# Activation transfers on the ScalarE queue, and every second weight load through a staging buffer

### What does this kernel compute?

```python
def _mixer(h, p, lam_init, rope, ctx):
    (q_a, kv_a, k_pe, dq, dk, dv, gq, gk, gv, u, gate_in, merge_in) = jnp.split(h @ p['w_in'], points, axis=-1)
    ...
    o_a = _sweep_query_blocks(...)          # latent attention, 8 heads
    o_b = _sweep_query_blocks(diff_block, (dq,))   # differential attention
    o_c = _sweep_query_blocks(...)          # grouped-query attention
    y_f, hf_last = _ssm_direction(ug, s0_f, ...)   # scan forwards
    y_b, hb_last = _ssm_direction(jnp.flip(ug, axis=1), s0_b, ...)
    o_d = y * jax.nn.sigmoid(y @ p['ssm_glu_w'] + p['ssm_glu_b'])
    br = jnp.stack([o_a, o_b, o_c, o_d], axis=2) * jax.nn.silu(gate_in.reshape(b, t, N_BRANCH, BRANCH_WIDTH))
    br = jnp.einsum('btnw,nwd->btnd', br, p['w_branch_out'])
    merged = jnp.sum(jax.nn.sigmoid(merge_in.reshape(b, t, N_BRANCH, D_MODEL)) * br, axis=2)
    out = merged @ p['w_out']
```

### Which lines change?

Every transfer of activations, tables and scratch in stages A, B, S and C is issued on ScalarE (`AQ = 'act'`) instead of SyncE. In stages A and C the weight loads are counted; every second one goes, as float32, through one of two staging buffers by the SyncE queue, and ScalarE or VectorE, in turn, casts it to bfloat16. The others, and those of fewer than 128 columns, stay as they were. The ring of temporaries `tmpf` shrinks from 20 to 16, and the arena grows from 64 to 66 pages.

```diff
-    tmpf = Ring([sb([128, 512], F32, 'tmpf') for _ in range(20)])
+    tmpf = Ring([sb([128, 512], F32, 'tmpf') for _ in range(16)])
...
-    ARENA_WORDS = 64 * PAGE
+    ARENA_WORDS = 66 * PAGE
...
+    AQ = 'act'
...
+        wstage = Ring([arena.alloc([128, 8, 512], F32) for _ in range(2)])
+        lw = [0]
+
         def load_w(src2d, rows, c0, ncols):
             wb = wring.next()
             kk = rows // 128
             src = src2d[:, c0:c0 + ncols].rearrange("(k p) c -> p k c", p=128)
-            P.op('pool', lambda e: e.dma_start(out=wb[:, 0:kk, 0:ncols], in_=src), writes=[wb], dma=True)
+            lw[0] += 1
+            if lw[0] % 2 == 0 or ncols < 128:
+                P.op('pool', lambda e: e.dma_start(out=wb[:, 0:kk, 0:ncols], in_=src), writes=[wb], dma=True)
+            else:
+                ws = wstage.next()
+                P.op('sp', lambda e: e.dma_start(out=ws[:, 0:kk, 0:ncols], in_=src), writes=[ws], dma=True)
+                if (lw[0] // 2) % 2 == 0:
+                    P.op('act', lambda e: e.activation(out=wb[:, 0:kk, 0:ncols], in_=ws[:, 0:kk, 0:ncols], func=AF.Copy),
+                         reads=[ws], writes=[wb])
+                else:
+                    P.op('dve', lambda e: e.tensor_copy(out=wb[:, 0:kk, 0:ncols], in_=ws[:, 0:kk, 0:ncols]),
+                         reads=[ws], writes=[wb])
             return wb
...
         def store(dst, src_buf, src_ap, wkeys):
-            P.op('sp', lambda e: e.dma_start(out=dst, in_=src_ap), reads=[src_buf], writes=wkeys, dma=True)
+            P.op(AQ, lambda e: e.dma_start(out=dst, in_=src_ap), reads=[src_buf], writes=wkeys, dma=True)
...
-                    P.op('sp', lambda e, xt=xt, r0=r0: e.dma_start(out=xt[:, :], in_=u.xin[r0:r0 + 128, :]),
+                    P.op(AQ, lambda e, xt=xt, r0=r0: e.dma_start(out=xt[:, :], in_=u.xin[r0:r0 + 128, :]),
                          writes=[xt], dma=True)
...
-            P.op('sp', lambda e: e.dma_start(out=kT[:, 0:nkt4, :], in_=scr[kname][:, :, 0:S]), reads=[kname],
+            P.op(AQ, lambda e: e.dma_start(out=kT[:, 0:nkt4, :], in_=scr[kname][:, :, 0:S]), reads=[kname],
                  writes=[kT], dma=True)
...
-                P.op('sp', lambda e, t0=t0: e.dma_start(out=hT[:], in_=u.hTs[:, :, t0:t0 + 512]), reads=[('hT', u.i)],
+                P.op(AQ, lambda e, t0=t0: e.dma_start(out=hT[:], in_=u.hTs[:, :, t0:t0 + 512]), reads=[('hT', u.i)],
                      writes=[hT], dma=True)
```

More of the change, by code:

```diff
@@ L482, in out_tokmajor @@
                 transpose_to(sg[:, 0:nfeat], sg, src_ap[:, tt * 128:(tt + 1) * 128], src_buf, nfeat, 128)
-                P.op('sp', lambda e, sg=sg, tt=tt: e.dma_start(out=dst_rows(tt), in_=sg[:, 0:nfeat]),
+                P.op(AQ, lambda e, sg=sg, tt=tt: e.dma_start(out=dst_rows(tt), in_=sg[:, 0:nfeat]),
                      reads=[sg], dma=True)
@@ L498, in mla_kv_expand @@
                 r0 = kc0 + tt * 128
-                P.op('sp', lambda e, sg2=sg2, r0=r0: e.dma_start(out=scr['v_m'][r0:r0 + 128, :], in_=sg2[:, 0, :]),
+                P.op(AQ, lambda e, sg2=sg2, r0=r0: e.dma_start(out=scr['v_m'][r0:r0 + 128, :], in_=sg2[:, 0, :]),
                      reads=[sg2], writes=['v_m'], dma=True)
@@ L505, in cache_T @@
                     xt = xtok.next()
-                    P.op('sp', lambda e, xt=xt, tt=tt: e.dma_start(out=xt[:, 0:nfeat],
+                    P.op(AQ, lambda e, xt=xt, tt=tt: e.dma_start(out=xt[:, 0:nfeat],
                                                                    in_=src[tt * 128:(tt + 1) * 128, :]),
@@ L527, in stage_A_unit @@
                     out=sg[:, :, 0:w], in_=I[name][l].rearrange("(t p) c -> p t c", p=128)), writes=[sg], dma=True)
-                P.op('sp', lambda e, sg=sg, dst=dst, w=w: e.dma_start(
+                P.op(AQ, lambda e, sg=sg, dst=dst, w=w: e.dma_start(
                     out=scr[dst][0:512, :].rearrange("(t p) c -> p t c", p=128), in_=sg[:, :, 0:w]),
@@ L538, in prelude_own @@
                 acopy(hT[:, k, :], hT, hown[:, k, :], hown)
-            P.op('sp', lambda e: e.dma_start(out=u.xo[:], in_=xown[:]), reads=[xown], writes=[('xo', u.i)], dma=True)
-            P.op('sp', lambda e: e.dma_start(out=u.hTo[:], in_=hown[:]), reads=[hown], writes=[('hTo', u.i)], dma=True)
-            P.op('sp', lambda e: e.dma_start(out=rope64[:], in_=I['rope64o'].rearrange("a p t -> p a t")),
+            P.op(AQ, lambda e: e.dma_start(out=u.xo[:], in_=xown[:]), reads=[xown], writes=[('xo', u.i)], dma=True)
+            P.op(AQ, lambda e: e.dma_start(out=u.hTo[:], in_=hown[:]), reads=[hown], writes=[('hTo', u.i)], dma=True)
+            P.op(AQ, lambda e: e.dma_start(out=rope64[:], in_=I['rope64o'].rearrange("a p t -> p a t")),
                  writes=[rope64], dma=True)
-            P.op('sp', lambda e: e.dma_start(out=rope32[:], in_=I['rope32o'].rearrange("a p t -> p a t")),
+            P.op(AQ, lambda e: e.dma_start(out=rope32[:], in_=I['rope32o'].rearrange("a p t -> p a t")),
                  writes=[rope32], dma=True)
@@ L554, in prelude @@
                         transpose_to(xT[:, k, tt * 128:(tt + 1) * 128], xT, xt[:, k * 128:(k + 1) * 128], xt, 128, 128)
-                P.op('sp', lambda e, t0=t0: e.dma_start(out=u.xres[:, :, t0:t0 + 512], in_=xT[:]),
+                P.op(AQ, lambda e, t0=t0: e.dma_start(out=u.xres[:, :, t0:t0 + 512], in_=xT[:]),
                      reads=[xT], writes=[('xres', u.i)], dma=True)
             else:
-                P.op('sp', lambda e, t0=t0: e.dma_start(out=xT[:], in_=u.xres[:, :, t0:t0 + 512]),
+                P.op(AQ, lambda e, t0=t0: e.dma_start(out=xT[:], in_=u.xres[:, :, t0:t0 + 512]),
                      reads=[('xres', u.i)], writes=[xT], dma=True)
@@ L594, in prelude @@
             if u.sample:
-                P.op('sp', lambda e, t0=t0: e.dma_start(
+                P.op(AQ, lambda e, t0=t0: e.dma_start(
                     out=rope64[:], in_=I['rope64'][:, :, t0:t0 + 512].rearrange("a p t -> p a t")),
                     writes=[rope64], dma=True)
-                P.op('sp', lambda e, t0=t0: e.dma_start(
+                P.op(AQ, lambda e, t0=t0: e.dma_start(
                     out=rope32[:], in_=I['rope32'][:, :, t0:t0 + 512].rearrange("a p t -> p a t")),
@@ L747, in tm_cols @@
                         vcopy(sg[:, 0:ncols], sg, ps[:, 0:ncols], ps)
-                        P.op('sp', lambda e, sg=sg, tt=tt: e.dma_start(out=outrows(tt), in_=sg[:, 0:ncols]),
+                        P.op(AQ, lambda e, sg=sg, tt=tt: e.dma_start(out=outrows(tt), in_=sg[:, 0:ncols]),
                              reads=[sg], dma=True)
@@ L752, in tm_cols @@
                         acopy(sgb[:, 0, 0:ncols], sgb, ps[:, 0:ncols], ps)
-                    P.op('sp', lambda e, sgb=sgb, r0=r0: e.dma_start(out=dst_scr[r0:r0 + 128, :],
+                    P.op(AQ, lambda e, sgb=sgb, r0=r0: e.dma_start(out=dst_scr[r0:r0 + 128, :],
                                                                      in_=sgb[:, 0, 0:ncols]),
@@ L790, in load_ctx @@
         def load_ctx(kname, vname, vw, nkt4):
-            P.op('sp', lambda e: e.dma_start(out=kT[:, 0:nkt4, :], in_=scr[kname][:, :, 0:S]), reads=[kname],
+            P.op(AQ, lambda e: e.dma_start(out=kT[:, 0:nkt4, :], in_=scr[kname][:, :, 0:S]), reads=[kname],
                  writes=[kT], dma=True)
-            P.op('sp', lambda e: e.dma_start(out=vv[:, :, 0:vw],
+            P.op(AQ, lambda e: e.dma_start(out=vv[:, :, 0:vw],
                                              in_=scr[vname][0:S, :].rearrange("(t p) c -> p t c", p=128)),
@@ L838, in attention @@
         load_ctx('k_mn', 'v_m', 512, 4)
-        P.op('sp', lambda e: e.dma_start(out=kpe[:, :], in_=scr['k_mp'][:, 0:S]), reads=['k_mp'], writes=[kpe], dma=True)
+        P.op(AQ, lambda e: e.dma_start(out=kpe[:, :], in_=scr['k_mp'][:, 0:S]), reads=['k_mp'], writes=[kpe], dma=True)
         for b in range(nq):
             t0 = b * 512
-            P.op('sp', lambda e: e.dma_start(out=qT[:], in_=scr['q_mn'][:, :, t0:t0 + 512]), reads=['q_mn'],
+            P.op(AQ, lambda e: e.dma_start(out=qT[:], in_=scr['q_mn'][:, :, t0:t0 + 512]), reads=['q_mn'],
                  writes=[qT], dma=True)
-            P.op('sp', lambda e: e.dma_start(out=qpe[:], in_=scr['q_mp'][:, :, t0:t0 + 512]),
+            P.op(AQ, lambda e: e.dma_start(out=qpe[:], in_=scr['q_mp'][:, :, t0:t0 + 512]),
                  reads=['q_mp'], writes=[qpe], dma=True)
@@ L866, in attention @@
             run_heads(heads)
-            P.op('sp', lambda e: e.dma_start(out=u.oTs[:, 0:4, t0:t0 + 512], in_=og[:]),
+            P.op(AQ, lambda e: e.dma_start(out=u.oTs[:, 0:4, t0:t0 + 512], in_=og[:]),
                  reads=[og], writes=[('oT', u.i)], dma=True)
@@ L872, in attention @@
             t0 = b * 512
-            P.op('sp', lambda e: e.dma_start(out=qT[:], in_=scr['q_d'][:, :, t0:t0 + 512]), reads=['q_d'],
```

(41 more changed lines are left out.)

### Where does the old version spend its time?

How to read it: one execution, slowest core, us unless ns; L and a number is a source line. 1 busy time by engine, 2 the same in 40 slices (tenths; PEclk the granted TensorE clock), 3 DMA queues, 4 the chain that set the end, 5 groups by cost and what they waited for, 6 DMA issues and landing times.

```text
span 17256.2 us, 102279 instructions; the slowest of 8 cores (17223.8 to 17256.2 us)
## 1 busy us (share of the span) xinstructions
PE 8139.9 (47%) x21582; PEld 2198.7 (13%) x21582; DVE 6964.3 (40%) x9490; ACT 3641.6 (21%) x6989; POOL 3884.5 (23%) x3023
## 2 busy tenths in 40 slices
PE   5445899888885111111155555534982111111355
PEld 3112111111111000000012213111110000000122
DVE  2322001111111788888811110332014888888511
ACT  2223222333332111111111111322231111111111
POOL 0011000000000444454412221001002445444321
PEclk8567555555555555555567776656555555555576
DMA  3244100000000000000044444235000000000243
GB/s 87 67 96 92 32 6 3 15 5 3 9 5 4 2 2 0 2 0 2 0 91 80 83 90 96 68 75 104 15 7 6 0 2 0 2 2 0 45 76 75
DMA packets 547400, 584.18 MB, mean 34 GB/s; under 512 B 110768, under 2 KB 507504, under 8 KB 540912
## 3 DMA queue, kind: packets, MB, share of 16 engines
q0 software_dynamic: 307056, 285.14, 10.8%
q1 hardware_dynamic: 239744, 292.51, 5.3%
HBM read 714.12 MB, written 135.99 MB: 49 GB/s over the span
## 4 chain that ended last, share of the span: by engine, by line
PE 40%; DVE 27%; DMA 13%; issue 11%; ACT 5%; POOL 2%; DVEq 1%; SPq 1%; ACTq 0%; POOLq 0%
PE ps L154 40%; DVE tmpf L154 13%; DVE arena L154 9%; DMA arena<-w_in 7%; DVE tmpb L154 4%; ACT tmpf L154 4%; DMA arena<-w_in_sw 1%; POOL tmpf L154 1%; ACT arena L154 1%; DMA arena<-ssm_b 1%; DVEq L151 1%; POOL arena L154 1%; DMA arena<-w_mod 1%; ACT tmpb L154 1%; SPq L154 0%
## 5 line engine op out<-in xcount | busy, mean ns | idle before, releaser
L154 PE MATMUL ps<-arena 128*128 128x512 bf16 (+4 forms) x16296 | 6348.9, 501 | 2778.3 <-DMA arena<-w_in 1061.0
L154 PE MATMUL ps<-tmpb,arena 128*128 128x512 bf16 x768 | 449.1, 585 | 4997.1 <-DVE tmpb L154 4997.1
L154 PEld LDWEIGHTS ps<-arena 128*128 128x128 bf16 (+2 forms) x16296 | 1723.4, 108 | 8092.9 <-issue 7431.0
L154 DVE RECIPROCAL tmpf<-ps 64x256 f32<-64x256 f32 (+3 forms) x312 | 739.3, 2370 | 4278.7 <-PE ps L154 4273.9
L154 ACT ACTIVATE arena<-ps 128x512 bf16<-128x512 f32 (+3 forms) x3190 | 1661.2, 530 | 3569.2 <-PE ps L154 3498.4
L154 POOL TENSOR_TENSOR tmpf<-tmpf,arena 128x512 f32<-128x512 f32 (+2 forms) x1152 | 1529.4, 1355 | 3065.8 <-ACT tmpf L154 2042.4
L154 ACT ACTIVATE tmpf<-ps 128x512 f32<-128x512 f32 (+2 forms) x1678 | 943.1, 589 | 5546.3 <-PE ps L154 5429.6
L154 POOL TENSOR_TENSOR tmpf<-arena 128x256 f32<-128x256 f32 (+1 forms) x1024 | 1492.5, 1488 | 1195.0 <-DVE arena L154 1195.0
L154 PE MATMUL ps<-arena,ones 128*128 128x512 bf16 (+1 forms) x2784 | 1681.6, 604 | 0.0
L154 DVE TENSOR_TENSOR tmpf<-tmpf,arena 128x512 f32<-128x512 f32 (+2 forms) x1152 | 997.3, 896 | 370.1 <-ACT tmpf L154 363.7
L154 DVE TENSOR_TENSOR arena<-tmpf 128x512 f32<-128x512 f32 (+2 forms) x1072 | 915.7, 888 | 143.8 <-ACT tmpf L154 43.8
(11 more groups left out here) (88 smaller groups left out, 3021.8 us busy)
## 6 DMA issues: line engine op xcount, KB each, us to landing
arena<-w_in POOLq DMA_DIRECT2D x162, 1024.0 KB, 9.7
arena<-w_bo POOLq DMA_DIRECT2D x72, 512.0 KB, 5.5
arena<-xres SPq DMA_DIRECT2D x14, 2048.0 KB, 14.9
xres<-arena SPq DMA_DIRECT2D x12, 2048.0 KB, 9.0
s_oT<-stageb SPq DMA_DIRECT2D x39, 512.0 KB, 3.1
arena<-w_in_sw POOLq DMA_DIRECT2D x18, 1024.0 KB, 15.7
arena<-w_out POOLq DMA_DIRECT2D x18, 1024.0 KB, 11.1
arena<-s_oT SPq DMA_DIRECT2D x8, 2048.0 KB, 17.1
```

What stands on the lines that cost most here:

```text
L154: ins = getattr(e, nm)(*a, **kw)
```

### How long did it take before?

| | |
|---|---|
| time, median of 2 runs | 17275.1 us (17256.85 to 17293.35) |
| the profiled execution: its own time, its span | 17258.03 us, 17256.2 us |
| TensorE matmul busy | 8139.9 us (47%) |
| VectorE busy | 6964.3 us (40%) |
| ScalarE busy | 3641.6 us (21%) |
| GpSimd busy | 3884.5 us (23%) |
| GpSimd's transfers (q0) | 285.14 MB |
| the other engines' transfers (q1) | 292.51 MB |

### Did it help?

The edit cost 1.5% of the run time.

The kernel after the change took 17563.32 us (median; 17531.85 to 17604.85), the kernel before it 17292.42 us in the same sessions. The ratio is 1.0146 (95% interval 1.0115 to 1.0177): 250 to 270 us slower, where 220 us faster had been forecast.

The account below looks back on a forecast made before the run. TensorE was taken to wait for just-in-time weight loads in stages A and C, about 1,400 us of the chain. 500 us off, less 130 and 150 us, gave net about 220 us: 17,060 us, range 16,750 to 17,380.

Parts of the forecast that it names:

- 220 us faster: Whole kernel: net gain after losses, 17,060 us predicted; faster by over 2%: 0.30, within 2%: 0.58.
- 500 us off by the staged loads: Stages A and C: every second weight load on SyncE's queue, running ahead, shortens TensorE's waits; 70 and 430 us together.
- 430 us: Staged loads standing alone, about 27 in C and 70 in A: a 9 us wait becomes a cast, 4 to 5 us each.
- 70 us of it for 1 us per pair in stage C: Stage C: w_bo leaves the exposed load, but the next staged load overlaps w_in; 1 us per pair, 72 pairs.
- 130 us for lost prefetch: Stage A token loads and cache loads lose prefetch in ScalarE's program order: 50 loads at 2 to 3 us.
- 150 us for waiting stores and the smaller ring in the scans: Waiting stores, and 16 instead of 20 temporaries in the scan stage, add perhaps 150 us.
- A slower end: Scans: smaller ring stops GpSimd and ScalarE running ahead of VectorE; 10% of stage, about 17,700 us; slower by over 2%: 0.12.

### Why was the prediction wrong?

**The main cause of the measured outcome.** The gain that was forecast did not come, and the loss did. Staging every second weight load took 702 us off TensorE's waits for weights in stages A and C (core 0), but TensorE then waited 742 us more for what ScalarE and VectorE write, where the casts are. What is left is the cost of moving the activation transfers to ScalarE's queue. With these transfers moved and all weight loads left as they were, the kernel took 17512.32 us, 1.0141 times the kernel before it (17263.28 us beside it); the whole change is at 1.0146. In ScalarE's program order the loads are issued late, and evictions stand behind stores that wait. Three parts of this were measured. Putting the token and cache loads alone back on SyncE brought the changed kernel to 17364.22 us, 101 us above the kernel before; a part of that is a gain, since TensorE then waited less for tokens (26 us in stage A of layer 0) than before the change (70 us). Letting stores to one scratch tensor go without waiting for each other brought it to 17467.69 us, 204 us above. Moving only the token and cache loads in the kernel before cost a factor of 1.0045. These don't add up to one sum, since the waits hide each other; how the rest divides among the other transfers stays open.

**500 us off by the staged loads: the step that failed.** Of this sum 430 us came from 97 loads, 27 in stage C and 70 in stage A, at each of which a wait of about 9 us was to give way to a cast of up to 5 us. The cast's price was about right, the wait was not: its 9 us was read from one pair of loads in stage C and carried over to stage A. Before the change, TensorE's waits for weights in both stages A were 446.6 us over some 125 loads, 3.6 us each, less than the cast that was to replace them. Staging took 4.2 us off these waits for each of the 59 loads staged there (not 70), and 4.9 us of waiting for the casts came instead. In the two stages C the waits for weights fell by 456 us and those for the casts rose by 454. So nothing was left: 17512.32 us without the staged loads, 17563.32 us with them, at nearly the same ratio to the kernel before.

That the cast cost 4.9 us agrees with the forecast only by luck. Running, it took 3.62 us on ScalarE and 2.29 on VectorE for 4,096 columns; the rest is its place. The scheduler puts it right in front of the matmuls that use it, so it starts only after the evictions of the group before. In one block TensorE waited 21.50 us for a cast of 3.62 us, which stood behind four evictions and seven stores. With no cast in stage A, that stage was 51 and 67 us shorter in the two layers, and half of the cast waits turned into waits for the loads.

**70 us of it for 1 us per pair in stage C.** A pair is a load of w_bo and one of w_in. The forecast was that little would be gained, since the next staged w_bo would start while w_in is under way; one pair's two waits were 12.16 us before and 12.33 after. The reason holds in part: with 7/8 of w_bo's bytes left out, the wait for w_in fell by 1.1 us per pair. The other part was missed: TensorE waits 3.00 us for the cast of w_bo, which itself takes 1.22 us and stands behind the pair before. The Trainium skill (DMA: Bandwidth & Descriptors, section "Issuing engines are not separate DMA queues") says that transfers of all issuing engines run on the same 16 transfer engines and interleave, and that a second issuer saves only issue time. This pair agrees, with 12.33 us against 12.16.

**130 us for lost prefetch.** The mechanism was right: a token load is issued only after the transposes of the tile before have been evicted, and TensorE waits 4 to 6 us for each. Moved alone these loads cost 50 us of stage A; in the whole change TensorE's waits for tokens and caches in stage A of layer 0 rose from 113.8 to 208.9 us.

**150 us for waiting stores and the smaller ring in the scans.** The ring was over-priced: the scans grew by 4 to 6 us each. The stores cost in stage A instead, because each waits for the landing of the one before to the same tensor, which was overlooked; this was worth some 50 to 95 us. That the two losses of 130 and 150 us add up close to the 249 us measured with the transfers moved alone is in part luck. A slower end was named as possible, with the smaller ring in the scans as its cause, and that one did not happen.

### What carries over to other kernels?

Under a scheduler like this one, a transfer issued on an engine that computes holds up the work behind it for all that it waits for, and ordering stores by whole tensors turns each store into a wait for the last one's landing; on a queue of transfers alone that delays only the transfers behind it. Before a wait is priced, read it in the stage where it is to be saved: 9 us in one pair of stage C, 3.6 us a load in stage A. A load that lands earlier is worth only as much as the step behind it can be started earlier: look for the place of that step, here a cast, in its engine's order, and not only at its duration. Before a queue is split, ask which loads could run ahead on the queue that is left: here the token loads, left on SyncE without the stores, brought the changed kernel from 17563.32 to 17364.22 us.

### What did the runs show that was not expected?

- With the staged part of the weights read as every second bfloat16 word (the upper halves of float32), TensorE loaded weights no slower: 324.69 us for 3,065 weight loads in stage A of layer 0, against 326.06 us for 3,061 with packed weights.
- A sum of GpSimd that takes 1.26 us took 2.11 us where VectorE's cast of 1.22 us ran beside it. The Trainium skill (SBUF — State Buffer, section "SBUF: two separate sides") says that the two engines share a pair of ports, which GpSimd, or VectorE in its two-port modes, holds for a whole instruction. The 0.85 us added agree with that: 0.99 us of the cast were left when the sum began. All 36 sums of this kind that ran beside a VectorE cast on core 0 took 1.88 us or more, the other 324 at most 1.27. GpSimd issues the load of w_in only after this sum, so in the pairs of stage C the cast also delays that load.
- A cast of 4,096 columns took 2.29 us on VectorE and 3.62 us on ScalarE.
